# Dropping VectorE's second wait ahead of each weight panel's low part in a two-layer encoder kernel

## The diff under test

In `rest_panel`, which VectorE runs for each of the 402 panels, the wait for `panel_used` is taken out. The wait for `hi_ready` of the same panel stays. ScalarE counts `hi_ready` for panel n only after it has itself waited for the same value of `panel_used`.

```diff
             def rest_panel(n0, e=None):

                 dve.wait_ge(hi_ready, number(n0 + 1, e))
-                if n0 >= SPLIT:
-                    dve.wait_ge(panel_used, number(n0 - SPLIT + 1, e))
                 nc.vector.tensor_tensor(w_lo[:, n0 % SPLIT, :], raw[:, n0 % RAW, :],
                                         w_hi[:, n0 % SPLIT, :].bitcast(fp32), ALU.subtract).then_inc(lo_ready, 1)
```

## What the kernel has to compute

```python
def swiglu(x, w_gate, w_up, w_down):
    return (jax.nn.silu(x @ w_gate) * (x @ w_up)) @ w_down

def moe_swiglu(x, router, w_gate, w_up, w_down):
    ...
    for e in range(N_EXPERTS):
        y = y + combine[:, e:e + 1] * swiglu(xt, w_gate[e], w_up[e], w_down[e]).astype(jnp.float32)
    ...

def reference(x, ...):
    for i in range(DEPTH):
        j = i // N_MIXERS
        mix = windowed_gqa(...) if i % N_MIXERS == 0 else conformer_conv(...)
        x = layer_norm(DN_ALPHA * x + mix, ln_mix_g[i], ln_mix_b[i])
        ffn = swiglu(...) if i % 2 == 0 else moe_swiglu(...)
        x = layer_norm(DN_ALPHA * x + ffn, ln_ffn_g[i], ln_ffn_b[i])
    return x
```

## Where the time went without the edit

| | |
|---|---|
| time, median of 3 runs | 1814.76 us (1812.46 to 1817.0) |
| span of the profiled execution | 1811.0 us |
| TensorE busy | 1659.4 us, 92% |
| VectorE busy | 1263.9 us, 70% |
| ScalarE busy | 980.9 us, 54% |
| bytes moved, mean rate | 430.36 MB, 238 GB/s |
| mean granted TensorE clock | 0.965 |

### Profiler output for the unedited kernel

How to read it: one execution, slowest core, us unless ns; L and a number is a source line. 1 busy time by engine, 2 the same in 40 slices (tenths; PEclk the granted TensorE clock), 3 DMA queues, 4 the chain that set the end, 5 groups by cost and what they waited for, 6 DMA issues and landing times.

```text
span 1811.0 us, 21757 instructions
## 1 busy us (share of the span) xinstructions
PE 1659.4 (92%) x7593; PEld 1347.3 (74%) x7594; DVE 1263.9 (70%) x1018; ACT 980.9 (54%) x836; POOL 98.1 (5%) x110
## 2 busy tenths in 40 slices
PE   6689999987877999999998998998998998998996
PEld 5567888877765787888876876886886786786785
DVE  4774444479966985644446886886886886985987
ACT  3633333342734775333335765765765775775773
POOL 0010000037302000000000000000000000000000
PEclk9989999988978999999998999999999999999999
DMA  9245555533033996555545996996996996996992
GB/s 287 77 142 200 186 186 186 186 125 108 1 116 105 360 371 233 186 186 186 186 163 192 368 347 233 371 363 219 371 360 219 350 367 227 361 364 231 346 365 77
DMA packets 180765, 430.36 MB, mean 238 GB/s; under 512 B 6873, under 2 KB 7057, under 8 KB 180672
## 3 DMA queue, kind: packets, MB, share of 16 engines
q1 hardware_dynamic: 179136, 424.34, 66.8%
q0 software_dynamic: 1536, 4.91, 0.9%
HBM read 428.17 MB, written 1.05 MB: 237 GB/s over the span
## 4 chain that ended last, share of the span: by engine, by line
PE 76%; DVE 13%; issue 7%; ACT 2%; DVEq 1%; DMA 1%; POOL 0%; SPq 0%; ACTq 0%
PE psum L1024 24%; PE psum L1025 24%; PE psum L1026 24%; DVE w_lo L644 5%; ACT w_hi L438 1%; PE psum L1224 1%; PE psum L1252 1%; DVE y_acc L845 1%; DVE cv L900 1%; DVE hT_lo L780 1%; DMA raw<-in_attn_w_qkv_dram 1%; DVE probs L690 1%; DVE row_max L695 1%; DVE stats L740 0%; DVE cv L876 0%
## 5 line engine op out<-in xcount | busy, mean ns | idle before, releaser
L644 DVE TENSOR_TENSOR w_lo<-raw,w_hi 128x2048 fp32r<-128x2048 f32 x402 | 921.1, 2300 | 349.2 <-ACT w_hi L438 333.3
L438 ACT ACTIVATE w_hi<-raw 128x2048 fp32r<-128x2048 f32 x402 | 767.8, 1914 | 347.3 <-PE psum L1026 341.2
L1024 PE MATMUL psum<-w_hi,xg_hi 128*128 128x512 f32 x1008 | 410.9, 408 | 42.7 <-DVE w_lo L644 23.0
L1025 PE MATMUL psum<-w_lo,xg_hi 128*128 128x512 f32 x1008 | 403.3, 400 | 0.0
L1026 PE MATMUL psum<-w_hi,xg_lo 128*128 128x512 f32 x1008 | 402.8, 400 | 0.0
L1024 PEld LDWEIGHTS psum<-w_hi,xg_hi 128*128 128x128 f32 x1008 | 192.7, 191 | 92.9 <-DVE w_lo L644 28.3
L1024 PE MATMUL psum<-w_hi,hT_hi 128*128 128x512 f32 x616 | 244.9, 398 | 13.1 <-DVE hT_lo L780 13.1
L1025 PE MATMUL psum<-w_lo,hT_hi 128*128 128x512 f32 x616 | 243.8, 396 | 0.0
L1026 PE MATMUL psum<-w_hi,hT_lo 128*128 128x512 f32 x616 | 243.7, 396 | 0.0
L1026 PEld LDWEIGHTS psum<-w_hi,xg_lo 128*128 128x128 f32 x1008 | 192.3, 191 | 47.2
L1025 PEld LDWEIGHTS psum<-w_lo,xg_hi 128*128 128x128 f32 x1008 | 192.9, 191 | 43.6
(11 more groups left out here) (187 smaller groups left out, 1339.4 us busy)
## 6 DMA issues: line engine op xcount, KB each, us to landing
raw<-in_moe_w_gate_dram SPq DMA_DIRECT2D x114, 1024.0 KB, 6.0
raw<-in_moe_w_up_dram SPq DMA_DIRECT2D x112, 1024.0 KB, 6.1
raw<-in_moe_w_down_dram SPq DMA_DIRECT2D x112, 1024.0 KB, 5.7
raw<-in_ffn_w_gate_dram SPq DMA_DIRECT2D x14, 1024.0 KB, 5.2
raw<-in_ffn_w_up_dram SPq DMA_DIRECT2D x14, 1024.0 KB, 5.1
raw<-in_ffn_w_down_dram SPq DMA_DIRECT2D x14, 1024.0 KB, 4.9
raw<-in_conv_pw_w_dram SPq DMA_DIRECT2D x12, 1024.0 KB, 5.0
raw<-in_attn_w_qkv_dram SPq DMA_DIRECT2D x6, 1024.0 KB, 15.9
```

Source lines behind the costliest of these rows:

```text
L438: nc.scalar.activation(w_hi[:, n0 % SPLIT, :], raw[:, n0 % RAW, :], ACT.Copy).then_inc(hi_ready, 1)
L644: nc.vector.tensor_tensor(w_lo[:, n0 % SPLIT, :], raw[:, n0 % RAW, :], w_hi[:, n0 % SPLIT, :].bitcast(fp32), ALU.subtract).then_inc(lo_rea ...
L1024: nc.tensor.matmul(o, st[0], mv[0], start=start, stop=False)
L1025: nc.tensor.matmul(o, st[0], mv[1], start=False, stop=False)
```

## Expected

Most panels were taken as paced by TensorE's release, then ScalarE, then VectorE, with TensorE 76% of the span. Sequencer work of 1.3 us plus scraps made 1.8 us off, giving 1813 us, range 1802 to 1818.

## On the chip

Run time went down by 1.5%.

The kernel became faster: 1788.57 us (1784.53 to 1790.52, 4 runs) against 1814.4 us before (1812.46 to 1817.0, 4 runs), a ratio of 0.9853 with a 95% interval of 0.9838 to 0.9868. That is 26 us, and it lies outside the predicted range of 1802 to 1818 us. The profiled spans are 1811.0 and 1782.6 us, 28.4 us apart.

The account below looks back on a forecast made before the run.

Parts of the forecast that it names:

- the dropped wait held VectorE back no longer than the other one: In each panel, ScalarE has waited for the same count, so the dropped wait can't hold VectorE longer than `hi_ready`.
- 1.8 us for the sequencer's work: VectorE's sequencer work, bare only where VectorE comes late after an expert boundary: 1.3 us plus scraps, 1.8 us taken off.
- some scraps: Sequencer work in the rest of the kernel, which may add as much again as the boundary panels' 1.3 us.
- the stall at the expert boundary: VectorE stands 5.42 us near the loop's jump back, no wait shown; may move either way if it hangs on code layout.
- a tail: The boundary stall shrinking by 2 us at seven boundaries, which would make the time fall by 14 us.
- the 7.58 us: Taken as VectorE standing at another expert boundary, near the loop's jump back, with nothing shown that it waits for.
- its slower case: Boundary stall growing from 5.42 to 7.58 us at six boundaries, 13 us more, 1828 us; slower given 8%.

## Review

### Why the prediction was wrong, and what the time hangs on

**The main cause.** The change shortened VectorE's code, and the expert loop came to lie in three 8 KB pieces of code instead of four, so that VectorE no longer loads it anew at each turn. The packets of the code queue q14 fell from 50 to 14. Before, a turn between single-tile experts held a stall of 5.4 us at the jump back and one of 1.6 us at the jump into the branch. Four of the seven turns had these on the path that sets the end, at 7.1 us each, 28.4 us of the profiled span; the measured time fell by 26 us, from 1814.4 to 1788.57 us. That it is the code's place and not the executed waits is shown from both sides. With every wait of the loop kept and 26 waits dropped ahead of it, so that the loop's 367 instructions lay in three pieces, the kernel took 1786.87 us. With all waits dropped and 12 idle instructions put ahead of the loop, so that its 283 instructions reached 12 further, across a bound into a fourth piece, it took 1819.89 us; with 40 put there, again three pieces, 1787.44 us. With 84 idle instructions in a branch that seven of eight experts skip, which stretched the loop to four pieces, it took 1818.98 us.

**Right: the dropped wait held VectorE back no longer than the other one.** The prediction said that the rounded copy's count implies the release. The subtraction still takes 2300 ns, and the first 1115 us of the two profiles, with nearly half of the panels, are equal within 0.1 us.

**Too much to ask of the traces: 1.8 us for the sequencer's work.** The prediction took off 0.08 us at sixteen panels and some scraps. With the loop's waits kept and only 26 dropped ahead of it the kernel took 1786.87 us, with all of them dropped 1788.57 us. Their own cost is too small to be seen.

**Wrong: the stall at the expert boundary was left as it is.** This is the step that failed. The prediction saw that VectorE stands 5.42 us at the jump back of the expert loop with nothing to wait for, and said that it might hang on how the code lies, either way. It then left this term out of the sum and priced it as a tail, 14 us for 2 us at each of seven turns, and ended its range at 1802 us. In fact the stall went as a whole, at all turns, and four of them bore on the end, 28.4 us together. The profile's page had the clue: the queue q14 had loaded 50 packets of code before, 0.41 MB, and the trace shows that from the third expert to the last five of them came a turn, three of those at the jump. The change takes 84 of the loop's 367 instructions, which bears first on how many pieces its code lies in. The kernel with 12 instructions more and the changed one, 31 us apart, show that the stall comes or goes whole and does not shift by a little.

**Wrong: the size for one turn, and the number of turns.** The prediction priced a gain of 2 us at each of seven turns; it was 7.1 us at four. The jump's stall made TensorE wait 5.74 us before and 0.96 us after, 4.8 us less. The panel behind the long wait then ran at the lower of the two levels of TensorE's clock, 1.2 GHz (0.43 us a matmul against 0.23 us), 2.2 us for its twelve matmuls (5.14 us against 2.90 us). The granted clock of these four experts and turns went from 0.98 to 1.00. So about a third of the gain is the clock.

**Misread: the 7.58 us.** The prediction took this piece, at 953.75 us, for VectorE's stall at another boundary, and built its slower case on it. It is TensorE's: TensorE stood idle for 8.32 us until 961.33 us, while VectorE ran a step of 2.29 us at 955.45 us.

**Why three turns gave nothing.** VectorE's stall costs time only where TensorE runs out of prepared panels. TensorE's first matmul of an expert at each of the three earlier turns, before and then after (start us, us, engine, line, operation, idle before):

```profile
701.82 0.49 PE L1024 MATMUL psum<-w_hi,xg_hi 128*128 128x512 f32 x1 [0.36 <-issue]
...
961.33 0.79 PE L1024 MATMUL psum<-w_hi,xg_hi 128*128 128x512 f32 x1 [8.32 <-issue]
...
1100.62 0.79 PE L1024 MATMUL psum<-w_hi,xg_hi 128*128 128x512 f32 x1 [6.42 <-issue]
```

```profile
701.61 0.49 PE L1022 MATMUL psum<-w_hi,xg_hi 128*128 128x512 f32 x1 [0.36 <-issue]
...
961.09 0.79 PE L1022 MATMUL psum<-w_hi,xg_hi 128*128 128x512 f32 x1 [8.28 <-DVE w_lo L642]
...
1100.55 0.79 PE L1022 MATMUL psum<-w_hi,xg_hi 128*128 128x512 f32 x1 [6.63 <-issue]
```

At the turn into the two-tile expert (701.82 us) the two panels that are prepared ahead of the jump hold twice the matmuls. TensorE worked through them without a gap while VectorE stood, and the third was there in time. At the next two turns TensorE has a stall of its own, as long before as after, in which its code is loaded in 16 KB packets of the queue q8: four of them between 955 and 962 us and two between 1096 and 1101 us, in both kernels. The wait of 8.28 us after the change is put down to VectorE's subtraction, but that started 5.8 us sooner than before (958.56 against 964.33 us) and TensorE only 0.24 us sooner. Behind the third turn no packet of q8 is loaded in the loop any more, and there VectorE's stall stood alone.

**How much of the code is held.** The loops whose code lay in three pieces were not loaded again (14 or 15 packets in the whole run), those in four pieces were (49 or 50). The Trainium skill's page "Runtime: NRT & Kernel Launch", section "Instruction fetch mechanics", says that most engines, TensorE apart, hold 32 KiB of code, 512 instructions, that code is loaded ahead in sequence only, and that a taken branch whose target is not in the window that is held stalls until it is loaded. The 5.4 us at the jump agree. The same section of the Trainium skill gives the blocks as 16 KiB, of which two are held. Here VectorE's packets are 8192 bytes and the loads come 128 instructions apart, and the measurement decides. By bounds 256 apart, at 452 and 708, the loop before (instructions 486 to 852) and the one begun 26 earlier (460 to 826) would both lie in two blocks, yet the first took 1815 us and the second 1787 us. By bounds at 580 and 836 the changed loop (423 to 705) and the same one 12 further (435 to 717) would both lie in two, yet they took 1788.57 and 1819.89 us. An estimate that uses the 32 KiB of the Trainium skill's page beside these rows: four pieces of 8 KB are held, one of them is the piece loaded ahead, so three are left for a loop. No run tests this reading apart from the count of pieces.

**What stays open.** Where exactly the bounds lie was read from load times, to a few instructions, and only for this program; those of the loop's own pieces near 452 and 580 rest mostly on the distance of 128; the changed loop ended at 705, at most some instructions short of the bound near 708. That the packets of q14 that vanished belong to VectorE follows from their times and from the edits, since the profile does not name the engine. Why three packets are loaded at one jump, and why the second stall is 1.6 us in the kernel before and 2.7 to 3.0 us in the two slow kernels made from the changed one, was not looked into.

### What to carry to other kernels

Where a kernel has a runtime loop, look in the profile's page at the packets of the instruction queues and, in the chain, at pieces of "issue" of several microseconds beside a jump. If both are there, count the loop's instructions on that engine and where they lie against the 128-instruction bounds before pricing any edit: here three pieces of 8 KB ran free and four cost 7 us a turn, at the turns where TensorE ran out of prepared panels. An edit far ahead of the loop, or in a branch that is not taken, then moves the time as much as one in the loop. And a measured gain of that kind is fragile: 12 instructions more ahead of the loop took it all back, from 1788.57 to 1819.89 us.

### What the runs showed of the hardware

- VectorE's code came in packets of 8192 bytes, 128 instructions; TensorE's in 16384 bytes (43 packets, 0.70 MB).
- A VectorE loop of 367 instructions in three such pieces was not loaded again within the loop (15 packets in the whole run); one of 283 in four pieces was (49 packets).
- The jump back to code that had to be loaded cost VectorE 5.3 to 5.6 us at the last four turns of the loop, and the jump into the branch behind it 1.6 to 3.0 us more.
